# A new order of the stages of an HGRN2 head, and another split of the state's update between ScalarE and VectorE

**Trace summary.** How to read it: one execution, slowest core, us unless ns; L and a number is a source line. 1 busy time by engine, 2 the same in 40 slices (tenths; PEclk the granted TensorE clock), 3 DMA queues, 4 the chain that set the end, 5 groups by cost and what they waited for, 6 DMA issues and landing times.

```text
span 3377.5 us, 49658 instructions; the slowest of 8 cores (3335.0 to 3377.5 us)
## 1 busy us (share of the span) xinstructions
PE 2760.1 (82%) x14275; PEld 1273.0 (38%) x14538; DVE 2121.6 (63%) x3537; ACT 1429.5 (42%) x3228; POOL 681.2 (20%) x656
## 2 busy tenths in 40 slices
PE   5777889987788889976777878989877777889895
PEld 2333434433333434432333333444333333434442
DVE  4556575676555566677656657576765657475766
ACT  3444455234544464254343424721434343256223
POOL 1222210011222210053323222000222232210011
PEclk8889999998888999987788889999988889999998
DMA  4332435441331525537565452353335654533431
GB/s 99 54 54 35 66 63 80 71 69 27 54 54 23 102 33 93 97 73 164 138 134 134 113 136 62 71 96 63 61 81 130 135 127 114 129 69 67 86 70 51
DMA packets 88534, 285.21 MB, mean 84 GB/s; under 512 B 9168, under 2 KB 15312, under 8 KB 69840
## 3 DMA queue, kind: packets, MB, share of 16 engines
q0 software_dynamic: 28672, 176.21, 31.0%
q1 hardware_dynamic: 59600, 105.82, 10.7%
HBM read 409.62 MB, written 48.56 MB: 136 GB/s over the span
## 4 chain that ended last, share of the span: by engine, by line
PE 43%; DVE 18%; issue 16%; DMA 12%; ACT 8%; POOL 1%; DVEq 1%; SPq 1%; ACTq 0%; another core or an unknown queue 0%; POOLq 0%
PE pR L850 11%; PE pR L775 9%; DMA ss_out<-ssm 5%; PE pR L839 5%; PE pR L670 5%; DVE hn L1172 5%; DMA Sf<-sp_out 4%; PE pR L642 4%; PE pR L801 3%; ACT og L1056 2%; DVE C L1350 2%; DVE ssm L1306 2%; ACT Sf L1037 1%; DMA SQ<-lnraw 1%; DVE vh L1247 1%
## 5 line engine op out<-in xcount | busy, mean ns | idle before, releaser
L670 PE MATMUL pR<-w,hn 128*128 128x512 bf16 (+1 forms) x2114 | 599.7, 434 | 30.3 <-ACT szh L1002 9.3
L775 PE MATMUL pR<-gT,w 128*128 128x512 bf16 x1988 | 470.6, 390 | 11.3 <-ACT gT L1072 3.2
L850 PE MATMUL pR<-hn,w 128*128 128x512 bf16 x1992 | 460.7, 383 | 23.0 <-DVE C L1437 20.4
L670 PEld LDWEIGHTS pR<-w,hn 128*128 128x128 bf16 (+1 forms) x2176 | 227.0, 109 | 306.3 <-issue 151.3
L642 PE MATMUL pR<-hn,w 128*128 128x512 bf16 x985 | 286.0, 429 | 53.4 <-DVE ssm L1306 21.2
L924 ACT ACTIVATE SQ<-hT 128x512 f32<-128x512 f32 (+1 forms) x272 | 167.7, 630 | 354.6 <-DVE hT L1332 196.7
L775 PEld LDWEIGHTS pR<-gT,w 128*128 128x128 bf16 x2048 | 200.5, 100 | 248.8 <-issue 37.5
L850 PEld LDWEIGHTS pR<-hn,w 128*128 128x128 bf16 x2048 | 196.8, 99 | 246.4 <-issue 31.8
L801 PE MATMUL pR<-hn,w 128*128 128x512 bf16 x1006 | 260.7, 400 | 15.1 <-DVE hn L1172 5.4
L1002 ACT ACTIVATE szh<-pR 128x256 bf16<-128x256 f32 x256 | 96.8, 380 | 392.7 <-DVE vh L1247 392.7
L1332 DVE TENSOR_TENSOR hT<-hT,pR 128x512 f32<-128x512 f32 x256 | 172.1, 682 | 139.7 <-PE pR L775 137.3
(11 more groups left out here) (190 smaller groups left out, 4265.7 us busy)
## 6 DMA issues: line engine op xcount, KB each, us to landing
w<-WAVZ POOLq DMA_DIRECT2D x32, 1024.0 KB, 10.5
w<-WO POOLq DMA_DIRECT2D x32, 1024.0 KB, 10.8
w<-WBUZ POOLq DMA_DIRECT2D x32, 1024.0 KB, 10.2
ssm<-st_in SPq DMA_DIRECT2D x128, 256.0 KB, 3.2
ss_out<-ssm SPq DMA_DIRECT2D x128, 256.0 KB, 3.2
w<-WAQF POOLq DMA_DIRECT2D x32, 512.0 KB, 7.1
w<-WG POOLq DMA_DIRECT2D x16, 1024.0 KB, 10.2
w<-WBV POOLq DMA_DIRECT2D x16, 1024.0 KB, 11.0
```

The source lines that it names most:

```text
L670: ins = mm(pp[0:M, :], lhsT=hn[:, kt, lt * 128:lt * 128 + M], rhs=w[:, kt, :], start=(kt == 0), stop=(kt == 7))
L775: ins = mm(pp[:, :], lhsT=w[:, a, (m % 4) * 128:(m % 4 + 1) * 128], rhs=gT[:, 8 * g + a, 512 * b:512 * b + 512], start=(a == 0), stop=(a = ...
L850: ins = mm(pp[:, :], lhsT=w[:, kt, off:off + 128], rhs=hn[:, kt, 512 * b:512 * b + 512], start=(kt == 0), stop=(kt == 7))
```

**Old kernel.**

| what | value |
|---|---|
| time, median of 3 runs (range) | 3374.52 us (3366.16 to 3503.45) |
| the profiled execution's own time | 3378.95 us |
| its span on the slowest core | 3377.5 us |
| cores | 3335.0 to 3377.5 us |
| TensorE busy | 2760.1 us (82%) |
| VectorE busy | 2121.6 us (63%) |
| ScalarE busy | 1429.5 us (42%) |
| GpSimd busy | 681.2 us (20%) |
| 2600 to 2700 us (second pass, layer 2): TensorE busy, granted clock | 69.17 us, 0.82 |
| 200 to 300 us (first pass, layer 0): TensorE busy, granted clock | 78.74 us, 0.88 |

**Reference program.**

```python
def step(S, inp):                                  # one chunk of a head
    qb, kb, vb, gb = inp
    b = jnp.cumsum(gb, axis=1)
    o_inter = jnp.einsum('bthk,bhkv->bthv', qb * jnp.exp(b), S)
    ...                                            # att: scores within the chunk, with their decay
    o = o_inter + jnp.einsum('btsh,bshv->bthv', att, vb)
    b_last = b[:, -1]
    k_dec = kb * jnp.exp(b_last[:, None] - b)
    S = jnp.exp(b_last)[..., None] * S + jnp.einsum('bshk,bshv->bhkv', k_dec, vb)
    return S, o
```

**Change tried.** Before, VectorE formed the state at the tile's middle (Sf times the decay, less the product, from PSUM), and ScalarE scaled that to the tile's end and made the bf16 copy from it. Now ScalarE takes each product out of PSUM scaled to the tile's end (Ed), and VectorE carries the state by itself (the state times gch, the decay over the whole tile, less Ed) in four buffers Sx, of which the last tile writes Sf. The stages of a head are in a new order. The load of the second pass's state, formerly part of stage q2, is a stage of its own (sfl).

```diff
@@ mixer_a
     if p == 1:
         yield "stl", c0[0:2]
+        yield "sfl", c0
         yield "sbl", c0
...
-        seq += [("ktr", c + (0,))] + v[4] + [("att", c + (0,)), ("ktr", c + (1,))]
-        if p == 1 and h > 0:
+        seq += [("ktr", c + (0,))] + v[4] + [("att", c + (0,))]
+        if tail:
             seq += [("sfin", (i, p, h - 1)), ("tls", (i, p, h - 1))]
         if h > 0:
             seq += [("tp", (i, p, h - 1, 1))]
-        seq += qa[0] + [("ra", c + (0,))] + v[5] + qa[1] + su[0] + [("ra", c + (1,))] + qa[2]
-        if p == 1 and h > 0:
+        seq += v[5] + [("ktr", c + (1,)), ("ra", c + (0,)), ("att", c + (1,))] + qa[0] + v[6] + [("ra", c + (1,))] + su[0]
+        if p == 1 and not last:
+            seq += [("sfl", n)]
+        if tail:
             seq += [("tps", (i, p, h - 1))]
-        seq += v[6] + [("rb", c + (0,))] + su[1] + qa[3] + [("att", c + (1,))] + qb[0] + su[2] + [("ra", c + (2,))]
-        seq += so + v[7]
+        seq += [("rb", c + (0,))] + v[7]
...
-        seq += [("rb", c + (1,)), ("tl", c + (0,))] + qa[4] + su[3] + qb[1] + [("ra", c + (3,))] + qb[2]
+        seq += su[1] + qa[1] + [("ra", c + (2,)), ("rb", c + (1,)), ("tl", c + (0,))] + su[2] + qb[0] + so + su[3] + qb[1]
+        seq += [("ra", c + (3,))] + su[4] + qa[2] + [("rb", c + (2,)), ("tp", c + (0,))] + su[5] + nv[0] + su[6] + [("rb", c + (3,)), ("tl", c + (1,))]
+        seq += qa[3] + nv[1] + su[7]
+        if p == 1 and not last:
+            seq += [("sbl", n), ("q2", n), ("vz", n + (8,))]
+        seq += qa[4] + qb[2] + nv[2] + qb[3]
         if h >= 4 and not last:
             seq += out(1)
-        seq += su[4] + nv[0] + [("rb", c + (2,))] + qb[3] + su[5] + [("tp", c + (0,))] + nv[1] + su[6] + [("rb", c + (3,)), ("tl", c + (1,))]
-        seq += nv[2] + su[7] + qb[4]
+        seq += nv[3]
         if p == 1 and not last:
-            seq += [("sbl", n), ("q2", n), ("vz", n + (8,)), ("sprep", n)]
-        seq += nv[3]
+            seq += [("sprep", n)]
+        seq += qb[4]
@@ buffers
-            Sx = sa("Sx", [128, 2, 256])
+            Sx = sa("Sx", [128, 4, 256])
+        Ed = [SQ[1 + t // 2][:, 256 * (t % 2):256 * (t % 2) + 256] for t in range(4)]
@@ TensorE, ra
-                pe.wait_ge(s_u, 2 * (n - 1))
+                pe.wait_ge(s_ed, 2 * (n - 1))
@@ ScalarE, state_copy and ra
-                fn(out=Sb[:, t % NSB, :], in_=Sf[:, h % 2, :], func=AF.Copy, scale=mch[:, h % 2, t:t + 1]).then_inc(s_sb, 1)
-            def state_end(c, t):
...
-                fn(out=Sf[:, h % 2, :], in_=Sx[:, t % 2, :], func=AF.Copy, scale=lch[:, h % 2, t:t + 1]).then_inc(s_st, 1)
+                fn(out=Sb[:, t % NSB, :], in_=src, func=AF.Copy, scale=mch[:, h % 2, t:t + 1]).then_inc(s_sb, 1)
...
-                for t in (2 * j, 2 * j + 1):
-                    state_end(c, t)
-                    if t < 7:
-                        state_copy(c, t + 1)
+                act.wait_ge(s_pd, RA[c + (j,)])
+                for e in range(2):
+                    t = 2 * j + e
...
+                    fn(out=Ed[t % 4], in_=pD[:, 256 * e:256 * e + 256], func=AF.Copy, scale=lch[:, h % 2, t:t + 1]).then_inc(s_ed, 1)
+                for t in (2 * j + 1, 2 * j + 2):
+                    if t < 8:
+                        state_copy(c, t)
@@ VectorE, qr and ra
+                tt(out=gch[:, h % 2, 4 * b:4 * b + 4], in0=middle, in1=halves(X[1])[:, :, 1, 63], op=ALU.mult).then_inc(s_dc, 1)
...
-                        stt(out=dst, in0=Sf[:, h % 2, :], scalar=mch[:, h % 2, t:t + 1], in1=pd, op0=ALU.mult, op1=ALU.subtract).then_inc(s_u, 1)
+                            dve.wait_ge(s_u, U[c + (t - 1,)])
+                            start = Sx[:, (t - 1) % 4, :]
+                        stt(out=dst, in0=start, scalar=gch[:, h % 2, t:t + 1], in1=Ed[t % 4], op0=ALU.mult, op1=ALU.subtract).then_inc(s_u, 1)
@@ SyncE
-            def q2(i, p, h):
+            def sfl(i, p, h):
                 c = (i, p, h)
...
                 if j == 3:
-                    sp.wait_ge(s_st, U[i, p, h, 7])
+                    sp.wait_ge(s_u, U[i, p, h, 7])
```

More of the change, by code:

```diff
@@ L208, in mixer_a @@
             seq += [("w", (("wo", i, p, 1, 0), 0)), ("w", (("wp", i, p), 5))]
-        seq += [("ktr", c + (0,))] + v[4] + [("att", c + (0,)), ("ktr", c + (1,))]
-        if p == 1 and h > 0:
+        tail = p == 1 and h > 0
+        seq += [("ktr", c + (0,))] + v[4] + [("att", c + (0,))]
+        if tail:
             seq += [("sfin", (i, p, h - 1)), ("tls", (i, p, h - 1))]
@@ L398, in build @@
             lch = sa("lch", [128, 2, 8])
+            gch = sa("gch", [128, 2, 8])
             Sf = sa("Sf", [128, 2, 256])
@@ L534, in build @@
         s_vc, s_tr, s_trd, s_att, s_am = sems("v_copied", "transposed", "transposed_read", "scores", "scores_masked")
-        s_pd, s_u, s_st, s_sb, s_o, s_ss, s_og = sems("state_product", "state_mid", "state_end", "state_bf16", "o_product", "o_square", "o_gated")
+        s_pd, s_ed, s_u, s_sb, s_o, s_ss, s_og = sems("state_product", "state_product_scaled", "state", "state_bf16", "o_product", "o_square", "o_gated")
         s_re, s_rp, s_on, s_res, s_ons = sems("o_mean_square", "o_rstd", "o_scaled", "o_sample_rstd", "o_sample_scaled")
@@ L1019, in state_copy @@
                     act.wait_ge(d_sl[h % 2], 16 * ((SMP[c] + 1) // 2))
+                    src = Sf[:, h % 2, :]
                 else:
-                    act.wait_ge(s_st, U[c + (t - 1,)])
+                    act.wait_ge(s_u, U[c + (t - 1,)])
+                    src = Sx[:, (t - 1) % 4, :]
                 act.wait_ge(s_dc, QR[c + (t // 4,)])
@@ L1042, in ra @@
                     state_copy(c, 0)
-                for t in (2 * j, 2 * j + 1):
-                    state_end(c, t)
-                    if t < 7:
-                        state_copy(c, t + 1)
+                act.wait_ge(s_pd, RA[c + (j,)])
+                for e in range(2):
+                    t = 2 * j + e
+                    act.wait_ge(s_dc, QR[c + (t // 4,)])
+                    if U[c + (t,)] > 4:
+                        act.wait_ge(s_u, U[c + (t,)] - 4)
+                    fn(out=Ed[t % 4], in_=pD[:, 256 * e:256 * e + 256], func=AF.Copy, scale=lch[:, h % 2, t:t + 1]).then_inc(s_ed, 1)
+                for t in (2 * j + 1, 2 * j + 2):
+                    if t < 8:
+                        state_copy(c, t)
             def rb(i, p, h, j):
@@ L1198, in qr @@
                 if prev is not None and before(prev) is not None:
-                    dve.wait_ge(s_st, U[before(prev) + (7,)])
+                    dve.wait_ge(s_sb, SBN[before(prev) + (7,)])
                 middle = halves(X[1])[:, :, 0, 63]
                 cp(out=mch[:, h % 2, 4 * b:4 * b + 4], in_=middle)
-                cp(out=lch[:, h % 2, 4 * b:4 * b + 4], in_=halves(X[1])[:, :, 1, 63]).then_inc(s_dc, 1)
+                cp(out=lch[:, h % 2, 4 * b:4 * b + 4], in_=halves(X[1])[:, :, 1, 63])
+                tt(out=gch[:, h % 2, 4 * b:4 * b + 4], in0=middle, in1=halves(X[1])[:, :, 1, 63], op=ALU.mult).then_inc(s_dc, 1)
                 nc.vector.reciprocal(out=mi[:, b, :], in_=middle).then_inc(s_mi, 1)
                 dve.wait_ge(s_mi, n)
+                dve.wait_ge(s_dc, n)
                 first = halves(X[1])[:, :, 0, :]
@@ L1263, in ra @@
                 prev = before(c)
-                dve.wait_ge(s_pd, RA[c + (j,)])
                 for e in range(2):
                     t = 2 * j + e
[L1267 to L1273, removed]
+                    if t == 7:
+                        dst = Sf[:, h % 2, :]
+                        if p == 0:
+                            dve.wait_ge(d_sp[h % 2], 16 * (state_turn(c) - 1))
+                        else:
+                            dve.wait_ge(s_sb, SBN[c + (0,)])
+                    else:
+                        dst = Sx[:, t % 4, :]
+                        if t >= 4:
+                            dve.wait_ge(s_sb, SBN[c + (t - 3,)])
+                        elif prev is not None:
+                            dve.wait_ge(s_sb, SBN[prev + ((5, 6, 7, 4)[t],)])
+                    dve.wait_ge(s_ed, U[c + (t,)])
                     if t == 0 and p == 0:
-                        ts(out=dst, in0=pd, scalar1=-1.0, scalar2=None, op0=ALU.mult).then_inc(s_u, 1)
+                        ts(out=dst, in0=Ed[0], scalar1=-1.0, scalar2=None, op0=ALU.mult).then_inc(s_u, 1)
                     else:
@@ L1278, in ra @@
                             dve.wait_ge(d_sl[h % 2], 16 * ((SMP[c] + 1) // 2))
-                        stt(out=dst, in0=Sf[:, h % 2, :], scalar=mch[:, h % 2, t:t + 1], in1=pd, op0=ALU.mult, op1=ALU.subtract).then_inc(s_u, 1)
+                            start = Sf[:, h % 2, :]
+                        else:
+                            dve.wait_ge(s_u, U[c + (t - 1,)])
+                            start = Sx[:, (t - 1) % 4, :]
+                        stt(out=dst, in0=start, scalar=gch[:, h % 2, t:t + 1], in1=Ed[t % 4], op0=ALU.mult, op1=ALU.subtract).then_inc(s_u, 1)
```

(2 more changed lines are left out.)

**Effect.** The kernel now needs 1.2% more time.

The changed kernel took 3413.34 us (median; 3408.79 to 3545.33), the kernel before beside it 3374.09 us: a ratio of 1.012 with a 95% interval of 1.009 to 1.0149. It is slower by about 40 us, where 85 us less was forecast. In some executions the cores of one die ran slower, whatever the kernel, so the ratios, and the times of kernels further down, are of undisturbed executions, and the medians are not used beyond this line.

The account below looks back on a forecast made before the run. TensorE was taken to end the work, idle about a quarter of the second pass through waits set by the order. Gains of 82.7 + 44.5 = 127 us, less about 37 and some 5, gave 85 us: 3290 us, between 3215 and 3375 us.

Parts of the forecast that it names:

- the late preparation: VectorE's preparation of the next head, pushed to a head's end where the transposes wait for it: a cost of some 5 us.
- the sample updates: Second pass: updates follow with fewer projections between, each needing a store; their wait, 36.7 us before, may double, about 37 us.
- TensorE's wait at the state products: HGRN2 layers, second pass: TensorE's 82.7 us wait for VectorE there was expected to go, counted wholly as gain.
- VectorE's wait for the state's load: Second pass: 61.3 us idle at ten heads, expected to go because the load is issued half a head earlier.
- the wait of the sample group's key product: Second pass: the product now stands several projections behind its inputs, so its 44.5 us wait should go.
- VectorE's idle time for ScalarE: VectorE's 111.8 us wait at ten heads for ScalarE's end of the state, among the waits expected to go.
- the split of the state's update: VectorE's step between tiles no longer passes ScalarE; hidden in most tiles, so nothing counted beyond the 82.7 us.
- 3.44 us or more for a store: Time each sample update's store needs on one queue, given as the reason the updates' wait may double.
- both counter terms: Losses set against the gain: about 37 us for the sample updates and some 5 us for the late preparation.
- a sure gain: The 127 us to gain: 82.7 us at the state products plus 44.5 us at the sample group's key product.
- the chance of a loss: Chance of 0.08 for slower by over 2%, beside 0.57 for faster by over 2% and 0.35 for within 2%.
- The losing case of the forecast: Stores and late preparation make each of 32 heads wait 6 us more, 192 us against 127 us, so 3440 us.

**Why the prediction was wrong.**

**The main cause.** The new order of the head puts the preparation of the next head (scans, reciprocals, scaled keys) at the end of the head, where the next head's transposes wait for it and for the copies that stand behind it. With these stages alone put back to where they stood, the new order and the new split took 0.9736 of the time before instead of 1.012, a difference of 3.8% or 130 us; 64 us of it show in the first pass and 68 us in the second, by the medians of the cores. That is more than the whole measured loss of 40 us. It takes both, the late preparation and the new order of the products: in the old order the late preparation alone cost nothing (0.9923 of the time before). The waits that went with it are the transposes' in the first pass (89.7 to 10.5 us on one core); in the second pass they are mainly the output products' wait for VectorE's gates (45.5 to 7.2 us) and the scores' wait for GpSimd's scaled queries (18.9 us to none).

**The step that failed.** The prediction saw the late preparation, "where the transposes wait for it", and priced it at some 5 us. It is the term that was mis-sized: in the new order it cost 130 us. No row stood behind the 5 us, and that in the second pass the late preparation would hold up output products and scores was not foreseen. VectorE's preparation of one head takes two reciprocals of 3.35 us and two scans of 1.23 us among others, and 32 heads have it. In the changed kernel's first pass alone TensorE waited 60.4 us in 14 waits for the key copy at the heads' boundaries and 29.3 us in 16 for the prepared keys (one core); with the preparation put back it was 5.4 and 5.1 us. The time then was 3277.1 to 3294.7 us, around the 3290 us that were forecast; but this is in part luck and does not confirm the rest of the sum, since TensorE's waits for the sample updates had grown by 66 us and not 37, the output products' wait had doubled (51.1 to 100.4 us, on the slowest cores), and 28 us were gained in the first pass.

**What was right.** TensorE's wait at the state products (82.7 us) and VectorE's wait for the state's load (61.3 us) went, and the wait of the sample group's key product fell from 44.5 to 1.9 us. The wait at the state products went with the order: with the new split alone TensorE still waited 52.5 us there, for VectorE's copies of the values. VectorE's idle time for ScalarE, 111.8 us before and named beside the other two, did not go: it became 160.8 us. That the split of the state's update brings little by itself was right as well: with the old order it took 1.0056 of the time before, and the second pass began within 8 us of its begin before on six cores (the other two had a lower granted clock in that run).

**The sample updates.** The forecast gave them 36.7 us of waits before and 37 us more. TensorE's waits on them were spread over more lines: 36.7 + 21.2 + 3.7 + 2.8 = 64 us, and they rose to 135 us, so doubling was right, the base too small, and this term too mis-sized: 71 us and not 37. The forecast's 3.44 us or more for a store was one store of the chain; the median store landed after 3.2 us. VectorE's idle time for the loads went from 14.8 to 133.5 us. With a fourth buffer, whose load waits for an older store, the changed kernel gained 73 us and the kernel before 22 us. The line of loads behind stores is therefore a second cost of the change, about 50 us, and not one to be added to the 130 us: with the preparation put back and three buffers the kernel reached its 3290 us although TensorE still waited 130 us in four lines for the updates (61.9 + 44.4 + 17.7 + 6.0). In the traces of the changed kernel and of the kernel before, SyncE's sequencer waits for such stores before it issues what comes next (us in total, times, longest us):

```profile
SPq L594 <- DMA ss_out<-ssm: 507.5, 121, 11.5
```

```profile
SPq L585 <- DMA ss_out<-ssm: 457.2, 120, 16.0
```

The Trainium skill states, in "DMA: Bandwidth & Descriptors", Anatomy of one DMA, which describes DMAs issued by GpSimd: a semaphore wait happens on the issuing sequencer before dispatch, and the DMA engines do not wait. For SyncE's queue these rows agree, 507.5 us.

**What of the cause is settled, and what is not.** The 33 us of the first pass come with the order and not with the split: the order alone with the old split began the second pass at 1598.1 us, the split alone at 1564.7 us, as before. The reciprocals are not the cause of that by themselves: without them in either kernel the gap was still 25 us. Over the whole run, though, the changed kernel was then not the slower one (3244.3 to 3254.5 us against 3263.64 us in one execution of the other), so they have a part in what the second pass lost. Nor is it one stage: with the last value tile moved ahead of the second reciprocal the wait for the key copy went and waits of 83.1 and 57.4 us on ScalarE's next copies came, at 1.0212 of the time before. And the late preparation costs only with the new order of products: made late alone in the kernel before, it took 0.9923 of the time. In that run the waits at the state products (82.7 us) went; in the new order these were gone already, so lateness had nothing left to bring. This last sentence is argued from the lists of waits; no run isolates it. The early reciprocals led to those waits in the first pass only: with them left out of the kernel before, the waits fell from 51.0 to 13.7 us there and rose from 16.1 to 45.2 us in the second pass (one core).

**The range.** 3215 to 3375 us missed the 3413 us because both counter terms were given as small sums beside a sure gain, and the chance of a loss followed from that. The losing case of the forecast named the two right terms, 6 us at each of 32 heads and 3440 us; the measured 3413 us lie nearer to it than to the 3290 us.

**What to carry to other kernels.**

When a list of stages is reordered, look at what each in-order engine has behind its longest operations at the new place, and price it as a wait per head or tile: four microseconds at a boundary that comes 14 times in a pass are 56 us. If a wait goes and the time does not fall, look which wait took its place before mending anything; moving one stage out of a line of engines can hand the place to the next, as it did here. And a change of several parts can lose by one of them: undo each by itself before the whole is judged.

**What the runs showed of the hardware.**

VectorE's state operation reads two tiles from SBUF since the change, where one operand came from PSUM before. It took 467 to 482 ns then, and 475 to 2051 ns after, with the same median (479 and 484 ns). The slow ones, 18 of 240 on core 0 by more than 0.1 us, lie beside GpSimd's scaling of the outputs. GpSimd and VectorE at one such place in the timeline of the changed kernel:

```profile
264.94 1.89 POOL L1594 TENSOR_TENSOR og<-og,rr 128x1024 bf16<-128x1024 bf16 x1 [0.20 <-POOL rr L1590]
```

```profile
265.50 1.61 DVE L1297 SCALAR_TENSOR_TENSOR Sx<-Sx,gch,SQ 128x256 f32<-128x256 f32 x1 [1.55 <-ACT SQ L1050]
267.22 0.48 DVE L1297 SCALAR_TENSOR_TENSOR Sf<-Sx,gch,SQ 128x256 f32<-128x256 f32 x1
```

The first operation begins while GpSimd works and ends at 267.11 us, 0.28 us after GpSimd's end at 266.83 us; the next, with GpSimd done, takes 0.48 us. In the kernel before, with one operand in PSUM, the operation took 0.48 us in the midst of the same GpSimd operation:

```profile
261.65 1.90 POOL L1576 TENSOR_TENSOR og<-og,rr 128x1024 bf16<-128x1024 bf16 x1 [0.20 <-POOL rr L1572]
```

```profile
262.36 0.48 DVE L1279 SCALAR_TENSOR_TENSOR Sx<-Sf,mch,pD 128x256 f32<-128x256 f32 x1 [0.70 <-ACT Sf L1037]
```

The Trainium skill states this in "SBUF — State Buffer", Who interferes with whom: a VectorE instruction with two SBUF inputs contends with a GpSimd instruction that reads SBUF, and one with at most one such input, outside VectorE's two-port modes, does not. The trace agrees on both sides, 2051 ns against 482 ns at most. It is no part of the loss in the first pass, since the new split with the old order, which has these operations too (up to 2098 ns), lost at most 8 us there on six cores.
